# Banded convolution strips on ScalarE, later short convolution, five square rows, and first gates ordered per engine

**Profiler page.** How to read it: one execution, slowest core, us unless ns; L and a number is a source line. 1 busy time by engine, 2 the same in 40 slices (tenths; PEclk the granted TensorE clock), 3 DMA queues, 4 the chain that set the end, 5 groups by cost and what they waited for, 6 DMA issues and landing times.

```text
span 4219.6 us, 69598 instructions; the slowest of 8 cores (4216.0 to 4219.6 us)
## 1 busy us (share of the span) xinstructions
PE 4101.0 (97%) x24576; PEld 2210.3 (52%) x24576; DVE 2432.6 (58%) x4424; ACT 1535.8 (36%) x2623; POOL 582.1 (14%) x574
## 2 busy tenths in 40 slices
PE   6999999999999999999999999999999999999998
PEld 3555555455555555545555555554555555555454
DVE  4883554554688265454568726545457873644645
ACT  5653112522566212242256621233235652124223
POOL 1710000000270000000037000000004500000000
PEclk9999999999999999999999999999999999999999
DMA  9332332224734133232653432224265243321325
GB/s 162 56 67 31 41 47 40 46 41 94 154 51 76 21 41 47 41 52 36 136 115 47 77 36 28 44 41 66 41 160 87 40 68 41 41 40 28 51 41 157
DMA packets 255299, 266.65 MB, mean 63 GB/s; under 512 B 10864, under 2 KB 247536, under 8 KB 254192
## 3 DMA queue, kind: packets, MB, share of 16 engines
q0 software_dynamic: 197120, 164.64, 28.7%
q1 hardware_dynamic: 57840, 97.56, 8.4%
HBM read 389.04 MB, written 46.66 MB: 103 GB/s over the span
## 4 chain that ended last, share of the span: by engine, by line
PE 83%; DVE 9%; issue 4%; ACT 2%; DMA 1%; SPq 0%; DVEq 0%; ACTq 0%
PE bank L568 74%; PE bank L657 6%; DVE S L1040 2%; DVE tmpD L1029 2%; PE bank L602 1%; DVE xn L1118 1%; DVE mbuf L995 1%; DMA S<-x 1%; PE bank L615 1%; PE bank L715 1%; PE bank L690 1%; DVE tmpD L1001 1%; DVE tmpD L1033 0%; DVE tmpD L1190 0%; ACT tmpD L844 0%
## 5 line engine op out<-in xcount | busy, mean ns | idle before, releaser
L568 PE MATMUL bank<-xn,wring 128*128 128x424 bf16 (+2 forms) x15360 | 2837.3, 343 | 45.1 <-DVE ab L1169 16.8
L568 PEld LDWEIGHTS bank<-xn,wring 128*128 128x128 bf16 x15360 | 1465.2, 98 | 1328.4 <-issue 75.6
L568 PE MATMUL bank<-S,wring 128*128 128x424 bf16 (+1 forms) x3520 | 701.4, 342 | 8.2 <-ACT tmpA L860 7.7
L860 ACT ACTIVATE tmpA<-bank,colh 128x424 f32<-128x424 f32 (+1 forms) x480 | 292.4, 613 | 982.6 <-PE bank L568 782.2
L1309 POOL DMA_DIRECT2D wring<-w_in x152 | 135.6, 895 | 2912.5 <-PE bank L568 2420.3
L568 PEld LDWEIGHTS bank<-S,wring 128*128 128x128 bf16 x3520 | 343.8, 98 | 294.0 <-issue 11.3
L1059 DVE SCALAR_TENSOR_TENSOR tmpA<-tmpA,bank 128x424 f32<-128x424 f32 (+1 forms) x320 | 190.2, 594 | 488.3 <-PE bank L568 485.6
L1055 DVE SCALAR_TENSOR_TENSOR mbuf<-tmpA,bank 128x424 bf16<-128x424 f32 (+1 forms) x160 | 95.1, 594 | 309.5 <-PE bank L568 302.4
L568 PE MATMUL bank<-mbuf,wring 128*128 128x424 bf16 (+1 forms) x1280 | 247.4, 342 | 0.0
L657 PE MATMUL bank<-wring,xn 128*128 128x512 bf16 (+1 forms) x1088 | 244.7, 379 | 0.0
L1062 DVE TENSOR_TENSOR mbuf<-tmpA,mbuf 128x424 bf16<-128x424 f32 (+1 forms) x320 | 191.5, 599 | 34.4 <-DVE tmpA L1059 1.4
(11 more groups left out here) (113 smaller groups left out, 3375.0 us busy)
## 6 DMA issues: line engine op xcount, KB each, us to landing
wring<-w_in POOLq DMA_DIRECT2D x56, 1024.0 KB, 11.6
wring<-w_in POOLq DMA_DIRECT2D x96, 512.0 KB, 10.9
xsc<-S SPq DMA_DIRECT2D x72, 212.0 KB, 9.6
S<-xsc SPq DMA_DIRECT2D x72, 212.0 KB, 9.2
S<-x SPq DMA_DIRECT2D x48, 212.0 KB, 12.5
nao<-sca SPq DMA_DIRECT2D x4, 2176.0 KB, 18.3
BiasB<-toep POOLq DMA_DIRECT2D x16, 512.0 KB, 12.9
squared<-toep POOLq DMA_DIRECT2D x16, 512.0 KB, 5.8
```

The lines of the kernel that those rows point to most:

```text
L568: ins = mm(b[:, 0:n], lhsT=W[:, k, col0:col0 + 128], rhs=rhs[k], start=(k == 0), stop=(k == NCH - 1))
L860: act(out=g[:, 0:n], in_=banks[s][:, 0:n], func=AF.Tanh, bias=colh[:, l % 2, j, br:br + 1], scale=0.5).then_inc(A["gate"].sem, A["gate"].t ...
```

**Old kernel.**

| | value |
|---|---|
| time, median of 3 runs | 4298.68 us (4219.77 to 4519.98) |
| profiled execution, its own time | 4221.18 us |
| profiled execution, its span | 4219.6 us (cores 4216.0 to 4219.6) |
| granted TensorE clock, mean of the cores | 0.996 to 0.997 |
| TensorE busy | 4101.0 us, 97% |
| VectorE busy | 2432.6 us, 58% |
| ScalarE busy | 1535.8 us, 36% |
| GpSimd busy | 582.1 us, 14% |
| share of the chain that ended last | TensorE 83%, VectorE 9%, issue 4%, ScalarE 2%, DMA 1% |

**Task.**

```python
def mixer_layer(x, conv_a_past, conv_c_past, lw):
    xn = rms_norm(x, norm_g)
    h = jnp.einsum('bld,de->ble', xn, w_in)  # (B, L, D_IN)
    a_val, a_gate, z_a, u, v, z_b, gb, gc, hc, z_c, gates = jnp.split(
        h, [int(i) for i in np.cumsum(WIDTHS)[:-1]], axis=-1)
    # branch A: Conformer convolution module
    a = a_val * jax.nn.sigmoid(a_gate)
    a_conv, new_a = causal_dwconv(a, conv_a_past, w_conv_a)      # 31 taps
    a_out = jax.nn.silu(layer_norm(a_conv + b_conv_a, ln_a_g, ln_a_b)) * jax.nn.silu(z_a)
    p_a = jnp.einsum('blc,cd->bld', a_out, w_proj_a)
    # branch B: chunked gMLP spatial gating
    vn = layer_norm(v, ln_b_g, ln_b_b)
    s = spatial_gate(u, vn, w_s, b_s)
    p_b = jnp.einsum('blc,cd->bld', s * jax.nn.silu(z_b), w_proj_b)
    # branch C: short gated convolution
    ci = gc * hc
    c_conv, new_c = causal_dwconv(ci, conv_c_past, w_conv_c)     # 3 taps
    p_c = jnp.einsum('blc,cd->bld', gb * c_conv * jax.nn.silu(z_c), w_proj_c)
    g = jax.nn.sigmoid(gates + b_gate).reshape(gates.shape[:-1] + (N_BRANCH, D_MODEL))
    m = g[..., 0, :] * p_a + g[..., 1, :] * p_b + g[..., 2, :] * p_c
    y = x + jnp.einsum('bld,de->ble', m, w_out)
    return y, new_a, new_c, vn
```

**Patch.**

- One of the four strips of the band was written by VectorE in each of four steps. In the last block of a layer, strips 1 and 2 are now written by ScalarE ("expa"); the convolution waits for both engines.
- Three of the units of C (channel block 1, tiles 2 to 4) stood behind channel blocks 0 to 2 of z_A; they now stand behind blocks 3 to 5.
- The ring of square rows has five rows in place of four.
- In layer 0, the two first gates of a tile are split in the list into the matmuls ("glup") and the rest ("gluv"); the norm of the next tile stands between them, and only the first tile is normalised ahead of the first gates. Weight blocks 1 to 3 are loaded once the blocks of x numbered 22, 31 and 39 have landed, in place of 15, 22 and 31.
- At the boundary between layers, the first gates of tiles 2 and 3 of the next layer stand between steps of the last norms.

```diff
--- before.py
+++ after.py
@@ -247,25 +247,21 @@
     w += [("vecs", 0), ("vect", 0)]
     w += [("pf", 0, u) for u in range(NCH, NHOME)]
     w.append(("consts",))
-    for ti in range(2):
-        for _ in norms(ti):
-            pass
-        if ti == 0:
-            drip(2 * NCH)
+    for _ in norms(0):
+        pass
+    drip(2 * NCH)
+    for ti in TI:
+        nx = norms(ti + 1) if ti + 1 < 5 else iter(())
+        for c in range(2):
+            w.append(("glup", 0, c, ti))
+            for _ in nx:
+                break
+        if ti == 4:
+            w.append(("st2", 0))
+        drip(2 * NCH)
+        w += [("gluv", 0, 0, ti), ("tin", 0, 0, ti), ("gluv", 0, 1, ti)]
+    finish()
     for l in range(DEPTH):
-        if l == 0:
-            for ti in TI:
-                if ti == 4:
-                    w.append(("st2", 0))
-                nx = norms(ti + 2) if ti + 2 < 5 else iter(())
-                for c in range(2):
-                    w.append(("glu", 0, c, ti))
-                    if c == 0:
-                        w.append(("tin", 0, 0, ti))
-                    drip(NCH)
-                    for _ in nx:
-                        break
-            finish()
         for c in range(2, NCH):
             for ti in TI:
                 w.append(("glu", l, c, ti))
@@ -293,9 +289,9 @@
         w += [("toa", l, 5, 2), ("spread", l, 6, 2), ("spread", l, 6, 3), ("expand", l, 6, 3), ("tout", l, 5, 3), ("sred", l, 5, 1)]
         w += [("cu", l, 0, 0), ("toa", l, 5, 3), ("convs", l, 5), ("sred", l, 6, 0)]
         w += [("conv", l, 6), ("tout", l, 6, 0), ("expand", l, 7, 0), ("tout", l, 6, 1)]
-        w += [("cu", l, 0, 1), ("toa", l, 6, 0), ("spread", l, 7, 0), ("toa", l, 6, 1), ("spread", l, 7, 1)]
-        w += [("expand", l, 7, 1), ("tout", l, 6, 2), ("expand", l, 7, 2), ("tout", l, 6, 3), ("sred", l, 6, 1)]
-        w += [("cu", l, 0, 2), ("spread", l, 7, 2), ("toa", l, 6, 2), ("spread", l, 7, 3), ("expand", l, 7, 3), ("sred", l, 7, 0)]
+        w += [("cu", l, 0, 1), ("expa", l, 7, 1), ("toa", l, 6, 0), ("spread", l, 7, 0), ("toa", l, 6, 1), ("spread", l, 7, 1)]
+        w += [("tout", l, 6, 2), ("tout", l, 6, 3), ("sred", l, 6, 1)]
+        w += [("cu", l, 0, 2), ("expa", l, 7, 2), ("spread", l, 7, 2), ("toa", l, 6, 2), ("spread", l, 7, 3), ("expand", l, 7, 3), ("sred", l, 7, 0)]
         w += [("cu", l, 0, 3), ("toa", l, 6, 3), ("convs", l, 6)]
         w += [("conv", l, 7), ("tout", l, 7, 0), ("tout", l, 7, 1), ("tout", l, 7, 2), ("toa", l, 7, 0), ("toa", l, 7, 1), ("tout", l, 7, 3)]
         w += [("cu", l, 0, 4), ("toa", l, 7, 2), ("toa", l, 7, 3), ("sred", l, 7, 1), ("cu", l, 1, 0), ("convs", l, 7)]
@@ -310,10 +306,10 @@
                 if pend:
                     w.append(pend)
                 pend = ("zb2", l, c, ti)
-            if c < 3:
+            if 3 <= c < 6:
                 w.append(pend)
                 pend = None
-                w.append(("cu", l, 1, 2 + c))
+                w.append(("cu", l, 1, c - 1))
         w.append(pend)
 
         def proj(br, hook):
@@ -382,12 +378,20 @@
                 square(l + 1, ti, j)
                 settle(5 if ti and j in (3, 4) else 3)
                 drip(4)
-            if ti >= 2:
+            if ti in (2, 3):
                 glus(ti - 2)
-        for ti in (3, 4):
+        if l + 1 < DEPTH:
+            finish(("xn", l + 1, 2, NCH - 1))
+            w += [("glu", l + 1, 0, 2), ("tin", l + 1, 0, 2)]
             settle(0)
-            drip(8)
-            glus(ti)
+            w.append(("glu", l + 1, 1, 2))
+            finish(("xn", l + 1, 3, NCH - 1))
+            drip(2)
+            w += [("glu", l + 1, 0, 3), ("tin", l + 1, 0, 3)]
+            drip(3)
+            w.append(("glu", l + 1, 1, 3))
+            drip(3)
+            glus(4)
     finish()
     return w
 
@@ -437,8 +441,8 @@
     tmpA = Ring([sb("tmpA%d" % i, [128, 512], F32) for i in range(4)])
     tmpD = Ring([sb("tmpD%d" % i, [128, 512], F32) for i in range(3)])
     accS = [sb("accS%d" % i, [128, NSTOK], F32) for i in range(2)]
-    squared = sb("squared", [128, 32 * NM], BF16)
-    tmpQ = Ring([squared[:, i * 512:i * 512 + SZ[0]] for i in range(4)])
+    squared = sb("squared", [128, 5 * SZ[0]], BF16)
+    tmpQ = Ring([squared[:, i * SZ[0]:(i + 1) * SZ[0]] for i in range(5)])
     tmpR = Ring([sb("tmpR%d" % i, [128, SZ[0]], F32) for i in range(2)])
     absx = sb("absx", [128, NCH * NS * 34], BF16)
     cis_ = sb("cis", [128, NCH, NS * 6], BF16)
@@ -499,7 +503,7 @@
         return buf3[:, c, COFF[ti]:COFF[ti] + CSZ[ti]]
 
     toep = mbuf[:, 0:128 * NM].rearrange("p (m r) -> p m r", r=128)
-    packed = [b.rearrange("p (m r) -> p m r", r=32) for b in (BiasB[:, :, :].rearrange("p g i -> p (g i)").bitcast(BF16), squared[:, :])]
+    packed = [b.rearrange("p (m r) -> p m r", r=32) for b in (BiasB[:, :, :].rearrange("p g i -> p (g i)").bitcast(BF16), squared[:, 0:32 * NM])]
     aT = mbuf[:, 8192:8192 + 32 * (NB + 1)].rearrange("p (i k) -> p i k", k=NB + 1)
     turn = [turn0[:, :], mbuf[:, 10272:10272 + SEQ]]
     zeroed = aT[:, :, 0:1]
@@ -579,7 +583,8 @@
         ring[0] = 7
         for s in work:
             k = s[0]
-            if k == "glu":
+            if k in ("glu", "glup"):
+                s = ("glu",) + s[1:]
                 _, l, c, ti = s
                 if c == 2 and ti == 0:
                     ring[0] = 4
@@ -592,6 +597,8 @@
             elif k == "conv":
                 _, l, c = s
                 pe.wait_ge(Dv["expand"], (l, c, 3))
+                if c == NCH - 1:
+                    pe.wait_ge(A["expand"], (l, c, 2))
                 pe.wait_ge(Pd["zeroed"], l)
                 pe.wait_ge(A["spread"], (l, c, 3))
                 for i in range(4):
@@ -768,7 +775,8 @@
         a.wait_ge(pool_const, "eps")
         for s in work:
             k = s[0]
-            if k == "glu":
+            if k in ("glu", "gluv"):
+                s = ("glu",) + s[1:]
                 _, l, c, ti = s
                 n = SZ[ti]
                 g = temp(s, (Dv["glu"], s))
@@ -801,6 +809,13 @@
                     a.wait_ge(prev)
                 act(out=sq, in_=src, func=AF.Square, bias=col(l, c, R_BCA), scale=0.5).then_inc(
                     A["conv_sq"].sem, A["conv_sq"].tick((l, c, ti)))
+            elif k == "expa":
+                _, l, c, q = s
+                a.wait_ge(psum_full, ("conv", l, c - 1))
+                a.wait_ge(const_ok, 0)
+                a.wait_ge(toep_ok[c % 2], (l, c))
+                act(out=toep[:, :, 32 * q:32 * q + 32], in_=packed[c % 2], func=AF.Copy, scale=qmask[:, q:q + 1]).then_inc(
+                    A["expand"].sem, A["expand"].tick((l, c, q)))
             elif k == "spread":
                 _, l, c, h = s
                 if c:
@@ -1301,7 +1317,7 @@
             if i >= NRING:
                 p.wait_ge(psum_full, wend.get(i - NRING))
             elif i:
-                u = (15, 22, 31)[i - 1]
+                u = (22, 31, 39)[i - 1]
                 p.wait_ge(x_back[u % NHOME], (0, u))
             pos = 0
             for c0, ncol in segs:
```

**Outcome.** The kernel now needs 0.53% more time.

The changed kernel is slower than the kernel before by 0.53%: the ratio is 1.0053, with a 95% interval of 1.0033 to 1.0073. The profiled execution took 4247.11 us with a span of 4245.6 us, against 4221.18 us with 4219.6 us.

What follows compares the result with a forecast made beforehand. The prediction took TensorE as the bound, busy 4101.0 us of a 4219.6 us span, so at most 118.6 us could be gained. Its terms, 6 + 7.5 + 2.5 = 16 us from 4220 us, gave 4204 us, range 4190 to 4220 us.

Steps and rivals of the forecast that it cites:

- the start: Up to the first gates in layer 0: x lands earlier and the first gates need only one normalised tile, gaining 6 us.
- the layer boundaries: Between layers: a fifth square row and gates ordered earlier save 2.5 us at each of three boundaries, 7.5 us.
- the inside of the layers: Within each layer: half of 25.0 us of waits for band and C product saved, 10 us returning elsewhere, leaving 2.5 us.
- The premise on x: At the start: weight blocks 1 to 3 wait for later tiles of x, so x, landing at about 63.6 us, lands earlier.
- The way to the other side: ScalarE's strips and later-drained first gates hold PSUM banks: TensorE waits 3 us more per layer, start stays DMA bound, 4232 us.

**Why the prediction was wrong.**

The forecast was 16 us less; measured were 26 us more by the spans. It was a sum of three terms: the start, the layer boundaries and the inside of the layers.

**The start was forecast to gain 6 us, and it lost 18 us. This is the step that failed, and the main cause of the measured outcome.** The start is the stretch up to the first banded convolution: it took 111.4 us in place of 93.4 us. The forecast took the start as bound by the landing of x, because the chain of waits of the kernel before ends in a landing at 63.6 us, and let weight blocks loaded later bring x earlier. It took the new order of the first gates for a gain, since they need only the first tile. It did not ask what stood behind the gates on TensorE's queue. It also read the matmuls at 76.6 us before as the third channel block of A; they are the first gates of the last tile, and TensorE waits 3.2 us for its scalings there. Before, the norm ran two tiles ahead of the gates; after, it ran one tile ahead, with two sums of squares between the two gates and six behind them. So the sums of the next tile waited for the gates of this one, and then ScalarE's factor and VectorE's eight scalings ran with TensorE idle for 6.3 to 7.6 us, at each of four tiles, in a loop of 17.6 us per tile. With the start alone put back (order and load thresholds) the first convolution started at 92.4 us in place of 111.4 us and the kernel took 4223.6 to 4229.4 us; with only the load thresholds put back it still started at 111.0 us; with the sums alone moved ahead of the gates it started at 78.1 us and the kernel took 4212.9 to 4218.6 us, 0.16% less than before. The lines of the trace add up: up to the first convolution TensorE waited 29.1 us for scaled tiles (5.4 us before), 12.7 us for squares (27.3 us) and 8.3 us for the first weight block (none), together 17.4 us more of the 18.0 us.

The premise on x was wrong too: with weight blocks 1 to 3 loaded later, the last block of x landed at 64.3 us, where it had landed at 63.6 us, and at 63.8 us with the thresholds alone put back. x has 40 blocks and 23 places, so the later blocks are requested only when scaled tiles give places back. In the changed kernel the request of the last x ends at 55.7 us (25.74 + 30.00 us), before at 46.2 us (25.94 + 20.24 us), with the sums ahead of the gates at 41.3 us (26.19 + 15.15 us), and there the last block landed at 52.7 us: the order on TensorE decides when x is asked for. And the first gates could not start before the first weight block had landed, at 25.0 us; they had started at 27.0 us before, so an order that only frees the first of them earlier could gain 2 us and no more.

**The layer boundaries were forecast to gain 7.5 us, and they lost 10.2 us.** That is on the slowest core; on each of the other seven it was 7.2 to 7.4 us. The forecast looked at the waits for squares, which a fifth row of squares and gates placed earlier were to shorten, and these did not shrink: 4.5 us in five places at the first boundary, before and after. What the change moved was the scaling of the last tile, which it cut into pieces of two, three and three with gate products between them. In VectorE's order a gate product stood ahead of the first scaling and waited for ScalarE, so the scalings began 2.5 us behind their factor; with the work put between them the last one ended 8.8 us behind the factor, before 4.7 us. So TensorE's wait for the scaled tile rose from 1.7 to 3.3 us at the first boundary (3.0 us at the other two). Behind it the granted clock fell to 0.50 on the slowest core and the next 80 matmuls took 17.15 in place of 14.39 us. A boundary, from the first sum of squares to the next layer's first convolution, had taken 103.9 to 104.0 us and now took 106.9 to 108.3 us. With the boundaries alone put back each took 103.9 to 104.0 us again; with the eight scalings kept together ahead of the products each took 102.0 to 102.2 us, and at the first of them TensorE had no wait.

**The inside of the layers was forecast to gain 2.5 us, and it gained 2.0 us** (3.16 us between the first convolution and the LayerNorm sums, less 1.20 us behind them). That the size came out near was luck, since neither half of the working did: 12.5 us of shorter waits and 10 us of new ones were forecast. The wait for VectorE's product of C fell by 5.0 us (16.8 to 11.8 us), but the wait for the written-out band did not fall (8.2 to 8.6 us), and 1.8 us came back as waits for ScalarE's write of the convolution result and 1.9 us as waits for ScalarE's temporaries. Added up, TensorE's waits from the first convolution to v fell by 0.3 us only, from 45.1 to 44.8 us; 1.2 us of the gain is less busy time of TensorE up to the LayerNorm sums (516.9 to 515.7 us), where less of the stretch was at the low clock. ScalarE's strips and the moved units of C were not run apart, so which of them took away the 5.0 us is not shown.

The way to the other side that the prediction named, held PSUM banks (TensorE's result buffers) with 3 us more of waits per layer, is not what happened: the new waits for ScalarE are 3.7 us over all four layers, and no stretch inside a layer is longer than before by more than half a microsecond.

What stays open: with the sums ahead of the gates the start is 15.4 us shorter than before. How much of that the new thresholds give and how much the order, was not run, nor were the two better orders, sums ahead of the gates at the start and the eight scalings in one piece at the boundaries, in one kernel.

**What to carry to other kernels.**

Where one engine's queue holds both the work of this tile and a small step that the next tile's preparation hangs on, put the small step first: with eight sums of squares between and behind the gates of the tile before, the first gates ran in a loop of 17.6 us per tile, with the sums ahead of the gates in one of 9.0 us. Judge a new order by the whole ring (TensorE's sum, ScalarE's factor, VectorE's scaling, TensorE's gate), not by when its first item can start. And keep the last link of such a ring in one piece: eight scalings that stood behind and between products of other work cost TensorE twice, 1.55 us as a longer wait and 2.76 us as slower matmuls after it.

**What the runs showed of the hardware.**

A wait of 3.0 us of TensorE does not always cost the same. In the changed kernel the wait for the last scaled tile took 3.0 us at the second boundary on all eight cores. On the slowest core the granted clock fell behind it and the next 80 matmuls took 16.00 us, so the stretch was 106.9 us; on the other seven the clock stayed at 1.00 and the stretch was 105.3 us (the 80 matmuls took 14.39 us on core 0). Behind the wait of 3.0 us at the third boundary the clock fell on all eight cores, and behind the 3.29 us at the first too. Behind the 1.74 us of the kernel before it fell on none.

The run with the sums moved ahead of the gates at the start has the unchanged boundaries of the changed kernel. Windows behind a wait of 3.0 us, first the third boundary of the changed kernel (the stretch took 106.9 us), then the first boundary of that run (105.3 us):

```profile
3220.00:3225.00 5.00, 3.60 (x11) 1.65 (x12) 1.26 (x3) 0.52 (x1) 0.00 (x0) 0.66 0.41 82
```

```profile
1100.00:1105.00 5.00, 2.86 (x17) 1.64 (x18) 1.99 (x4) 0.52 (x1) 0.00 (x0) 1.00 0.83 113
```

The wait of 2.9 to 3.0 us for VectorE's product of C did the same: in layer 0 of the changed kernel the stretch from the first convolution to the LayerNorm sums took 138.0 us on the slowest core, with a granted clock of 0.66 from 220 to 225 us, and 137.0 to 137.1 us on the other seven, where the clock stayed at 1.00 behind the wait. So cores of one execution that run the same instructions can differ by 1.0 or 1.6 us at one such wait. The Trainium skill, page "TensorE: Matmul & The Clock Gate", section "What's actually happening", says that the point at which the clock changes varies from run to run, because the monitor of the engine's activity runs freely of the kernel; the rows show that it varies, and do not show why.
